# The chunked RWKV scan: moving GpSimd's products, ScalarE's exponentials and VectorE's masks to other levels

### What does this kernel compute?

```python
def wkv_scan(s0, r, w, k, v, kk, kka, reverse):
    def step(s, inp):
        r_t, w_t, k_t, v_t, kk_t, b_t = inp
        sa = jnp.einsum('bhvk,bhk->bhv', s, kk_t)
        s = (s * w_t[:, :, None, :] - sa[..., None] * b_t[:, :, None, :]
             + v_t[..., None] * k_t[:, :, None, :])
        y = jnp.einsum('bhvk,bhk->bhv', s, r_t)
        return s, y
    ...
```

### Which lines change?

GpSimd multiplies the exponentials of a piece by key and by receptance: the two products of a piece stood together at one spot, after levels (2,4), (3,0) and (3,2) of the four pairs of a preparation; now each is a call of its own, at (2,3), (2,3), (3,0), (3,1), (3,3), (3,3). The first of them now waits until VectorE has made the unit keys, and ScalarE's first exponential of a piece no longer does. The products of `kd` move from (1,4), (1,5), (2,0) to (1,4), (2,0), (2,1). The exponentials of the first two pieces run a level sooner. VectorE masks the new scores between its evictions of X and T of levels 3 and 5 (before: after T of levels 3 and 4), and its preparation work of the places x3 and x5 goes to t3 and t4, that is behind the eviction of T of levels 3 and 4.

```diff
@@ gpsimd
-        def kr(t, c):
+        def kr(t, c, k):
             eng.wait_ge(exp_s, 3 * t + c + 1)
-            buf = bufs(t)[0]
-            for k, src in ((0, T_K), (1, T_R)):
-                eng.tensor_tensor(buf[:, :, k, piece(c)], buf[:, :, k, piece(c)],
-                                  z[:, src + t, piece(c)].unsqueeze(1).to_broadcast([P, 2, PIECE]), ALU.mult).then_inc(kr_p, 1)
+            buf = bufs(t)[0][:, :, k, piece(c)]
+            if k == 0:
+                eng.wait_ge(job_v, taken[("kb", t, c)])
+            eng.tensor_tensor(buf, buf, z[:, (T_K, T_R)[k] + t, piece(c)].unsqueeze(1).to_broadcast([P, 2, PIECE]), ALU.mult).then_inc(kr_p, 1)
...
-                if (r, q) in ((1, 4), (1, 5), (2, 0)):
-                    kd(t, ((1, 4), (1, 5), (2, 0)).index((r, q)))
-                if (r, q) in ((2, 4), (3, 0), (3, 2)):
-                    kr(t, ((2, 4), (3, 0), (3, 2)).index((r, q)))
+                spots = ((1, 4), (2, 0), (2, 1))
+                if (r, q) in spots:
+                    kd(t, spots.index((r, q)))
+                spots = ((2, 3), (2, 3), (3, 0), (3, 1), (3, 3), (3, 3))
+                for j in range(6):
+                    if spots[j] == (r, q):
+                        kr(t, j // 2, j % 2)
@@ scalar
-                eng.wait_ge(*((job_s, taken[("ks", 0, 0)]) if t == 0 else (job_v, taken[("kb", t, c)])))
+                eng.wait_ge(job_s, taken[("ks", t, 0)])
...
-                spots = ((2, 2), (2, 3), (2, 4), (2, 5), (3, 1), (3, 2))
+                spots = ((2, 1), (2, 2), (2, 3), (2, 4), (3, 1), (3, 2))
@@ vector
-        LATER = {(0, "t5"): ("inv", "s00"), (1, "t1"): ("s01",), (1, "t2"): ("h0", "c00"), (1, "x3"): ("c01", "o00"), (1, "x4"): ("o01", "s10"),
-                 (1, "x5"): ("s11",), (1, "t5"): ("h1", "c10"), (2, "t1"): ("c11", "o10"), (2, "t2"): ("o11",), (2, "x3"): ("s20",),
-                 (2, "x4"): ("s21", "u0"), (2, "x5"): ("h2", "c20", "c21"), (2, "t5"): ("o20", "o21"), (3, "x1"): ("u1",), (3, "t1"): ("n0", "k0"),
-                 (3, "t2"): ("n1",), (3, "x3"): ("k1",), (3, "t3"): ("f", "u2"), (3, "x4"): ("n2", "k2")}
...
+        LATER = {(0, "t5"): ("inv", "s00"), (1, "t1"): ("s01",), (1, "t2"): ("h0", "c00"), (1, "t3"): ("c01", "o00"), (1, "x4"): ("o01", "s10"),
+                 (1, "t4"): ("s11",), (1, "t5"): ("h1", "c10"), (2, "t1"): ("c11", "o10"), (2, "t2"): ("o11",), (2, "t3"): ("s20",),
+                 (2, "x4"): ("s21", "u0"), (2, "t4"): ("h2", "c20", "c21"), (2, "t5"): ("o20", "o21"), (3, "x1"): ("u1",), (3, "t1"): ("n0", "k0"),
+                 (3, "t2"): ("n1",), (3, "t3"): ("k1", "u2"), (3, "x4"): ("n2",), (3, "t4"): ("k2", "f")}
...
+                if new and lv in (3, 5):
+                    masked(new[lv // 4])
                 between(p, f"x{lv}")
                 take_t(p, lv)
...
-                    if new:
-                        masked(new[0])
                 if lv == 4:
                     if old:
                         move_state(old[1], 0)
                     spot(p, 0)
-                    if new:
-                        masked(new[1])
                     spot(p, 1)
```

More of the change, by code:

```diff
@@ L1412, in spot @@
                 take_job(name, t, c)
-        FIRST = {(0, "t1"): ("s00",), (0, "t2"): ("s01",), (0, "x3"): ("h0", "c00"), (0, "x4"): ("c01", "o00", "o01"),
[4 rows of a table removed]
-        LATER = {(0, "t5"): ("inv", "s00"), (1, "t1"): ("s01",), (1, "t2"): ("h0", "c00"), (1, "x3"): ("c01", "o00"), (1, "x4"): ("o01", "s10"),
[3 rows of a table removed]
-        SPREAD = {(1, "x5"): (0, 0), (1, "t5"): (0, 1), (2, "x1"): (0, 2), (2, "t1"): (1, 0), (2, "t2"): (1, 1), (2, "x3"): (1, 2),
+        FIRST = {(0, "t1"): ("s00",), (0, "t2"): ("s01",), (0, "t3"): ("h0", "c00"), (0, "x4"): ("c01", "o00", "o01"),
[4 rows of a table added]
+        LATER = {(0, "t5"): ("inv", "s00"), (1, "t1"): ("s01",), (1, "t2"): ("h0", "c00"), (1, "t3"): ("c01", "o00"), (1, "x4"): ("o01", "s10"),
[3 rows of a table added]
+        SPREAD = {(1, "t4"): (0, 0), (1, "t5"): (0, 1), (2, "x1"): (0, 2), (2, "t1"): (1, 0), (2, "t2"): (1, 1), (2, "t3"): (1, 2),
                   (3, "x1"): (2, 0), (3, "t1"): (2, 1), (3, "t2"): (2, 2)}
```

### Where does the old version spend its time?

How to read it: one execution, slowest core, us unless ns; L and a number is a source line. 1 busy time by engine, 2 the same in 40 slices (tenths; PEclk the granted TensorE clock), 3 DMA queues, 4 the chain that set the end, 5 groups by cost and what they waited for, 6 DMA issues and landing times.

```text
span 2831.7 us, 70826 instructions
## 1 busy us (share of the span) xinstructions
PE 2574.8 (91%) x30912; PEld 2279.5 (80%) x30912; DVE 1170.8 (41%) x3086; ACT 534.2 (19%) x1289; POOL 530.2 (19%) x553
## 2 busy tenths in 40 slices
PE   5998966787878879859999999999999999999997
PEld 3554535686767745449999999999999999999997
DVE  1399646667676633341332332133223213322313
ACT  4010053454533313300000000000000000000002
POOL 0684003745464410000000000000000000000000
PEclk7999977999999989969999999999999999999999
DMA  6332210000000032168776877877687777768766
GB/s 219 110 105 82 96 43 5 6 8 4 6 3 14 34 145 99 67 222 333 274 263 244 300 273 267 301 278 266 235 311 274 263 276 283 283 241 312 273 256 232
DMA packets 227175, 517.25 MB, mean 183 GB/s; under 512 B 9961, under 2 KB 33769, under 8 KB 226866
## 3 DMA queue, kind: packets, MB, share of 16 engines
q1 hardware_dynamic: 215298, 478.49, 45.8%
q0 software_dynamic: 8064, 21.83, 3.1%
q10 hardware_dynamic: 3632, 14.19, 1.3%
HBM read 488.15 MB, written 26.33 MB: 182 GB/s over the span
## 4 chain that ended last, share of the span: by engine, by line
PE 55%; DVE 1%; ACT 0%; DMA 0%; issue 0%; POOL 0%; ACTq 0%; DVEq 0%; POOLq 0%
PE ps_h L2535 36%; PE ps_ye L2545 17%; PE ps_i L2506 1%; PE ps_te L2513 1%; PE ps_te L2524 0%; DVE wide L2479 0%; DVE after L2389 0%; ACT after L2284 0%; DVE before L2388 0%; DMA prow<-probsT 0%; PE ps_i L2507 0%; DMA xp<-h,idx_p 0%; DVE same L2390 0%; DVE hot L2399 0%; PE ps_i L2514 0%
## 5 line engine op out<-in xcount | busy, mean ns | idle before, releaser
L2535 PE MATMUL ps_h<-xT,w1c 128*128 128x144 f32 x4096 | 546.8, 287 | 1.3 <-ACT xT L2262 1.3
L2535 PE MATMUL ps_h<-xT,w3c 128*128 128x144 f32 x4096 | 543.6, 286 | 0.0
L2535 PEld LDWEIGHTS ps_h<-xT,w1c 128*128 128x128 f32 x4096 | 520.3, 191 | 1.7 <-ACT xT L2262 1.7
L2535 PEld LDWEIGHTS ps_h<-xT,w3c 128*128 128x128 f32 x4096 | 519.0, 190 | 0.0
L2545 PE MATMUL ps_ye<-he,w2c 128*128 128x144 f32 x4096 | 512.1, 286 | 0.0
L2545 PEld LDWEIGHTS ps_ye<-he,w2c 128*128 128x128 f32 x4096 | 505.9, 190 | 0.0
L2449 DVE TENSOR_TENSOR u<-ps_h,sig 128x144 f32<-128x144 f32 x256 | 78.8, 308 | 808.0 <-ACT sig L2296 808.0
L2296 ACT ACTIVATE sig<-ps_h 128x144 f32<-128x144 f32 x256 | 74.2, 290 | 1204.4 <-PE ps_h L2535 1194.0
L565 PE MATMUL front_bank<-wide,win 128*128 128x384 f32 x912 | 299.6, 491 | 2.0 <-DVE wide L448 2.0
L565 PEld LDWEIGHTS front_bank<-wide,win 128*128 128x128 f32 x912 | 174.2, 192 | 129.2 <-issue 6.1
L945 POOL TENSOR_TENSOR lm<-cell,cst 128x256 f32<-128x256 f32 x216 | 161.6, 767 | 361.1 <-DVE cell L1320 250.3
(11 more groups left out here) (303 smaller groups left out, 2993.4 us busy)
## 6 DMA issues: line engine op xcount, KB each, us to landing
w1c<-in_w SPq DMA_DIRECT2D x64, 2048.0 KB, 8.0
w3c<-in_w SPq DMA_DIRECT2D x64, 2048.0 KB, 13.0
w2c<-in_w SPq DMA_DIRECT2D x64, 2048.0 KB, 13.2
ada<-in_ada_w SPq DMA_DIRECT2D x24, 1024.0 KB, 9.3
win<-in_w_in SPq DMA_DIRECT2D x19, 512.0 KB, 4.1
prow<-probsT ACTq DMA_DIRECT2D x16, 576.0 KB, 7.1
z<-in_x_all SPq DMA_DIRECT2D x3, 1536.0 KB, 17.0
acc<-wide SPq DMA_DIRECT2D x9, 512.0 KB, 2.7
```

Of the source, the lines that this page charges most:

```text
L2535: ins = eng.matmul(ps_h[g % 2][:, off:off + SLOTS], w[:, b, k, f * P:(f + 1) * P], xT[:, k], start=(k == 0), stop=(k == KT - 1))
```

### How long did it take before?

| What | Before |
|---|---|
| Median of 3 runs | 2832.38 us (2831.93 to 2832.87) |
| Profiled execution | 2833.55 us, span 2831.7 us |
| TensorE matmuls busy | 2574.8 us (91%) |
| VectorE busy | 1170.8 us (41%) |
| ScalarE busy | 534.2 us (19%) |
| GpSimd busy | 530.2 us (19%) |
| 610 to 700 us: PE, VectorE, GpSimd busy | 70.13, 68.32, 54.32 us of 90 |
| 700 to 742 us: PE, VectorE, GpSimd busy | 36.95, 22.73, 12.89 us of 42 |

### What was predicted before the run?

The prediction took the scan as bound by a chain through the levels, with no engine full. Its terms, -16 - 4 + 13 = -7 us, gave 2825 us, range 2811 to 2841.

### What happened to the run time?

About level: a run takes 0.32% more time than it did.

| | Before | After |
|---|---|---|
| Median (8 runs each) | 2832.62 us | 2841.41 us (2839.36 to 2846.16) |
| Ratio to before | | 1.0032 (95% interval 1.0018 to 1.0045) |
| Span profiled | 2831.7 us | 2839.5 us |

The last pair of the loop evicts its last T at 999.1 us before and at 1007.5 us after. So 8.4 us of the difference arise in the scan's loop, and the rest of the kernel passes them on. The first fence is of the page of the changed kernel, its busy times.

What follows compares the result with a forecast made beforehand.

Steps and rivals of the forecast that it cites:

- Where the scan is bound: Scan: no engine full; time is a chain of TensorE's X, eviction, T, eviction, next X, with GpSimd's scores as second input.
- The gain of the products: GpSimd's products a level later serve level 4's scores during the exponentials: 16 us over three tiles; parting others, 3 to 6.
- parting the others: In front of level 2: parting the other products takes away half a pair, about 1.8 us; another 3 to 6 us gained.
- The loss at the mask: Pair boundaries: mask starts near 723.4 instead of 721.08, next pair's first X up to 1.5 us later; 13 us lost.
- plain and other boundaries: Pair boundaries: 1.5 us lost at 7 plain ones, 0.3 us at 10 others, where preparation stood at x5.
- the preparation work's leaving its place in front of T: Pairs with preparation at x5: that work of 1 to 3 us leaves the gap, which evens out the late mask.
- The other side: Late mask at 17 boundaries: full 2.3 us each, 39 us against 20 gained, about 2851 us; 1.5 us each, near 2838.
- slower case: Late mask costing 1.5 us at each of 17 boundaries: time near 2838 us.
- the full price at each: Late mask costing its full 2.3 us at each of 17 boundaries, 39 us against 20 us gained: about 2851 us.

### Why the forecast of a small gain was wrong

**The main cause of the loss is the mask of level 5 between the evictions of X and T.** With that one mask put back behind the eviction of T of level 4, and all else as changed, the kernel took 2825.68 us, a ratio of 0.9959 to the kernel before, where the full change stands at 1.0032: 0.73%, about 21 us (15 to 26 us by the intervals of the two ratios). The change without it is a gain of 0.4%; with it, a loss of 0.3%. In the profiled executions the last T of the loop came about 12 us sooner with the mask back. From 446 us to that T, TensorE's matmuls were busy for 460.9 us with the mask back and for 460.4 us with it late, at a mean granted clock of 0.93 in both, so the difference between these two is waits and not the clock.

**The miss in parts.** The forecast was -7 us and the runs gave +9 us. Each part on top of the ones above it, rounded, with an uncertainty of 4 to 6 us:

| Part | Forecast | Measured |
|---|---|---|
| GpSimd's products and ScalarE's exponentials moved | -20 us | -11 us (0.9961) |
| VectorE's preparation work moved as well | not priced alone | +13 us (to 1.0006) |
| Mask of level 3 moved as well | not priced alone | -13 us (to 0.9959) |
| Mask of level 5 moved as well | +13 us, both masks | +21 us (to 1.0032) |

About half of the miss is a gain sized too high, half a loss sized too low; the two parts between cancel.

**Where the scan is bound: right.** The forecast said that the time is a chain through the levels, with GpSimd's scores as a second input of each X. The last T of the loop is evicted 8.4 us later and the end comes 7.8 us later.

**The gain of the products: right in mechanism, sized too high.** The forecast was 20 us: 16 from level 4's scores, which waited behind two products, and 4 from parting the others. TensorE's waits for these scores did fall from 18.0 to 0.7 us. But with GpSimd's and ScalarE's part alone the kernel was 10.6 us faster (0.9961). The term was missing what comes next in the chain: the waits for VectorE's evictions of X and of the last T rose from 11.5 to 25.1 us.

**The loss at the mask: the term that failed.** The forecast saw that the mask starts later and that GpSimd's last scores then come behind the eviction of T. It priced this at 1.5 us for 7 boundaries without preparation work and 0.3 us for 10 others, 13 us; the mask of level 5 measured 21 us. Two things were wrong.

- It left out what stands behind those scores in GpSimd's queue. At three boundaries, one for each prepared tile, the last bonus product comes behind the scores of the next pair, and TensorE has a job that reads it ahead of the next pair's first X. In the changed kernel GpSimd waited 4.55 us for the mask (2.45 us before), made the scores, then the bonus, and TensorE waited 4.59 us for it (1.90 us before). The three waits went from 4.8 to 13.8 us. The distance from the eviction of X of level 5 to that of X of level 1 grew by 4.1, 4.8 and 4.8 us at these three, and by 8.2 us at the other 14 together. With the last bonus put ahead of the scores the changed kernel fell from 1.0032 to 0.9981, 0.51%; the same edit in the kernel before gave 0.9969, 0.31%. By the waits the late mask costs 9 us through the bonus; the two gains differ by 6 us, which is no more than their uncertainty.
- The sorting into plain and other boundaries didn't hold. In the kernel before, TensorE's first X of the next pair starts 0.5 to 2.7 us behind the start of the eviction of T; in the changed kernel it starts 1.7 to 2.5 us behind it at 14 boundaries and 5.2 us at the three with the bonus. So what a boundary loses goes mostly by how late its first X was already. Behind pairs 4 and 8, where little preparation or normalisation work stood, it slipped from 0.57 to 1.75 us, near the 1.5 us forecast (the distance between the evictions of X grew by 0.6 us). Behind pair 2, among the others, that distance grew by 3.5 us, and behind pairs 13 and 15 by nothing, since there the first X had already come 2.1 us behind the eviction of T.

**What the forecast didn't price: VectorE's work in front of the eviction of X.** It took the preparation work's leaving its place in front of T as a help for the late mask only. That move fills the gap in which the masks stood. With both masks put back beside the moved work, the kernel took 2835.31 us (1.0006), and TensorE waited 37.1 us for evictions of X in the profiled execution (7.3 before). The products' gain was gone. With the mask of level 3 alone in its new place 0.47% came back, to 0.9959. That is no more than GpSimd's and ScalarE's part gave by itself (0.9961): within the 0.2% that such a difference carries, the move of the preparation work and that of the first mask cancel. The masks moved alone, with the preparation work where it was, cost 0.93%; beside the other moves both masks cost 0.26% (1.0032 against 1.0006).

**The other side, as the forecast gave it.** Its slower case, 1.5 us at each boundary, gave about 2838 us, and the full price at each 2851 us; the measured 2841.41 us lies between, and 0.4 us beyond the range's end at 2841. It had the right place for the loss, but not the bonus behind the scores, and with a gain of 11 us instead of its 20 the 1.5 us at each boundary would give about 2847 us. That the measured time lies so near the range's end is no support for its prices.

**What stays open.** The bonus's share of the cost of the mask of level 5 is not known: the waits say 9 us, the difference of two runs 6 us with an uncertainty as large, and the ends of the loop in the traces none. In TensorE's waits, the late mask of level 5 stands for 11.2 us more at the bonus, 9.9 us more at the last identity sum and 6.2 us more at the mask itself, less 7.5 us of shorter waits for the eviction of X; how the time splits among them was not run apart. The sum of waits also doesn't give the products' gain: 17.3 us of waits went and 13.6 us came back at the evictions, yet the time fell by 10.6 us. In the profiled execution of that kernel the matmuls of the loop were busy for 449.4 us instead of 453.3 us, at a granted clock of 0.96 instead of 0.94; why is not shown.

### What carries over to other kernels?

When an instruction is moved later on a queue that runs in order, price what stands behind it on every queue that it releases, and not only its own consumer: here the mask released scores, behind the scores stood a bonus product, and behind that a job of TensorE ahead of the next pair. The place between two evictions is free only for work whose reader comes much later; the mask of level 3 had two levels of slack there and was a gain of about 0.5%, once preparation work stood in its old place; the mask of level 5 had none and cost about 0.7%. When moves on one engine depend on each other for the same gap, test them one by one in both directions, since alone the masks cost 26 us and beside the other moves about 7.

### What did the runs show of the hardware?

A wait of 4.6 us cost TensorE more than its length. In the changed kernel's windows around the bonus wait behind pair 7 the granted clock falls. Each row has the window and its length in us, the busy us of TensorE's matmuls and weight loads, VectorE, ScalarE and GpSimd, then the granted clock, the DMA share and GB/s:

```profile
696.00:700.00 4.00, 2.36 (x82) 1.55 (x78) 3.88 (x11) 0.72 (x3) 0.00 (x0) 1.00 0.02 4
700.00:703.70 3.70, 0.00 (x0) 0.00 (x0) 0.77 (x2) 0.00 (x0) 3.49 (x5) 0.68 0.01 2
703.70:707.00 3.30, 3.26 (x56) 2.54 (x58) 0.56 (x1) 0.00 (x0) 1.25 (x2) 0.50 0.00 0
```

It is 1.00 ahead of the wait and 0.50 after it, that is 1.2 instead of 2.4 GHz. The four bonus matmuls then took 1.55 us instead of 0.86. In the kernel before, the wait of 1.90 us at the same place left the clock at 1.00:

```profile
691.00:693.00 2.00, 0.10 (x5) 0.10 (x4) 0.98 (x2) 0.72 (x3) 1.92 (x3) 1.00 0.02 4
693.00:697.00 4.00, 4.00 (x130) 3.69 (x134) 1.25 (x2) 1.69 (x3) 2.56 (x4) 1.00 0.02 4
```

The Trainium skill, "TensorE: Matmul & The Clock Gate", section "Part 1: The HAM clock gate", says that the clock is gated to half when TensorE has been idle. By that rule, the trace agrees: 0.50 behind the 4.59 us wait. The length of one wait doesn't decide it alone, though: in the changed kernel a gap of 2.2 us between matmuls (688.5 to 690.7 us) was followed by a mean clock of 0.69 from 692 to 696 us. Over the loop from 446 us to its last T the matmuls were busy for 453.3 us at 0.94 in the kernel before and for 460.4 us at 0.93 in the changed one. With the mask of level 5 put back it was 460.9 us, so that rise is not this mask's.
